# Alternating two heads' products between the partition halves in the recurrence levels of a hybrid attention kernel

## The diff under test

The four or two products of head 0 and those of head 1 no longer follow as two blocks: the loop over the heads is now the innermost, so that the products of the two heads alternate. The waits for both heads' banks stand ahead of the first product. Each head's signal is still raised by its own last product, which is the last but one of the level for head 0. The products, their operands, their number and the banks are the same.

```diff
--- before.py
+++ after.py
@@ -1052,32 +1052,36 @@
                         pe.wait_ge(*sig("k_sum").at((l, p)))
                     d = dec[:, decayed(i) % DECAYS]
                     T = TOK - act_t[0] * P
+                    banks, rs = [level_bank(i, h) for h in range(2)], [slice(64 * h, 64 * h + 64) for h in range(2)]
                     for h in range(2):
-                        bank = level_bank(i, h)
-                        r = slice(64 * h, 64 * h + 64)
                         if 2 * i + h >= 3:
                             pe.wait_ge(*level_read(l, 2 * i + h - 3))
-                        elif i == 0:
-                            pe.wait_ge(*sig("hq").at((l, 1)))
-                        if m <= 64:
-                            for t in act_t:
-                                o = (t - act_t[0]) * P
+                    if i == 0:
+                        pe.wait_ge(*sig("hq").at((l, 1)))
+                    mm = [None, None]
+                    if m <= 64:
+                        for t in act_t:
+                            o = (t - act_t[0]) * P
+                            for h, r in enumerate(rs):
                                 if m == 0:
                                     ks, qs = k_sum[r, p, t * P:(t + 1) * P], hqT[r, p, t * P:(t + 1) * P]
                                 else:
                                     ks, qs = d[r, T + o:T + o + P], d[r, o:o + P]
-                                mm = nc.tensor.matmul(bank[:, t * P:(t + 1) * P], ks, qs, start=True, stop=True)
-                        elif m == 128:
-                            for s in act_t:
-                                t = s + 1 - 2 * (s % 2)
-                                so, to = [(v - act_t[0]) * P for v in (s, t)]
-                                mm = nc.tensor.matmul(bank[:, s * P:(s + 1) * P], d[r, T + so:T + so + P], d[r, to:to + P], start=True, stop=True)
-                        else:
-                            for s in range(2):
-                                for way in range(2):
-                                    mm = nc.tensor.matmul(bank[:, s * SEQ:(s + 1) * SEQ], d[r, 2 * SEQ + way * SEQ + s * P:2 * SEQ + way * SEQ + (s + 1) * P],
-                                                          d[r, way * SEQ:(way + 1) * SEQ], start=(way == 0), stop=(way == 1))
-                        mm.then_inc(*sig("s_ps").did((l, i, h)))
+                                mm[h] = nc.tensor.matmul(banks[h][:, t * P:(t + 1) * P], ks, qs, start=True, stop=True)
+                    elif m == 128:
+                        for s in act_t:
+                            t = s + 1 - 2 * (s % 2)
+                            so, to = [(v - act_t[0]) * P for v in (s, t)]
+                            for h, r in enumerate(rs):
+                                mm[h] = nc.tensor.matmul(banks[h][:, s * P:(s + 1) * P], d[r, T + so:T + so + P], d[r, to:to + P], start=True, stop=True)
+                    else:
+                        for s in range(2):
+                            for way in range(2):
+                                for h, r in enumerate(rs):
+                                    mm[h] = nc.tensor.matmul(banks[h][:, s * SEQ:(s + 1) * SEQ], d[r, 2 * SEQ + way * SEQ + s * P:2 * SEQ + way * SEQ + (s + 1) * P],
+                                                             d[r, way * SEQ:(way + 1) * SEQ], start=(way == 0), stop=(way == 1))
+                    for h in range(2):
+                        mm[h].then_inc(*sig("s_ps").did((l, i, h)))
 
                 def hg_products(p):
```

## The computation

```
# 4 heads of 64 key and 64 value dimensions; g = log of the forget gate
b      = cumsum(g)                                    # over tokens
rel    = exp(b[t] - b[s])  for s <= t, else 0         # per key dimension
scores = sum_d q[t, d] * rel[t, s, d] * k[s, d]
o      = scores @ v  (+ the state carried in from earlier tokens)
# backward: the same on reversed tokens; the two outputs are added
# layer 0 computes context and latent tokens, layer 1 latent tokens only
```

## Where the time went without the edit

| what | value |
|---|---|
| time, median of 3 runs | 1922.48 us (1920.61 to 1923.13) |
| profiled execution | 1921.86 us, span 1920.1 us |
| TensorE matmul busy | 1824.7 us (95%) |
| TensorE weight loads busy | 1465.5 us (76%) |
| VectorE, ScalarE, GpSimd busy | 1243.2 us (65%), 1004.4 us (52%), 97.1 us (5%) |
| granted TensorE clock, mean | 0.977 |
| chain that ended last, share of TensorE | 82% |
| matmuls of the levels m up to 64 (L1069) | 384 records, 97.7 to 929.4 us |

### One profiled run, no edit

The page is one execution under the profiler, slowest core; times in us unless marked ns, Lnnn a source line. Parts: engine busy times, 40 slices in busy tenths (PEclk is TensorE's granted clock), DMA queues, the critical chain, the costliest instruction groups (busy, mean ns, idle before and its releaser), DMA issues.

```text
span 1920.1 us, 25661 instructions
## 1 busy us (share of the span) xinstructions
PE 1824.7 (95%) x9086; PEld 1465.5 (76%) x9086; DVE 1243.2 (65%) x1460; ACT 1004.4 (52%) x1171; POOL 97.1 (5%) x148
## 2 busy tenths in 40 slices
PE   5999999899999999998999889999999999999997
PEld 3888855687888888887756678888888888888886
DVE  2654456544333333653564578998898898989897
ACT  3633345533222222452335467777777777777775
POOL 0254000000000000023200000000000000000000
PEclk9999999999999999998998889999999999999999
DMA  8321156423223222232264459999999999999997
GB/s 303 125 74 47 56 197 223 152 66 106 93 88 110 67 88 92 92 116 66 80 198 154 155 193 376 358 364 330 361 363 369 324 360 367 363 327 363 360 365 261
DMA packets 213164, 410.28 MB, mean 214 GB/s; under 512 B 13761, under 2 KB 62017, under 8 KB 213057
## 3 DMA queue, kind: packets, MB, share of 16 engines
q1 hardware_dynamic: 213056, 408.76, 61.4%
HBM read 407.66 MB, written 1.05 MB: 213 GB/s over the span
## 4 chain that ended last, share of the span: by engine, by line
PE 82%; DVE 7%; issue 5%; ACT 4%; DMA 1%; POOL 1%; ACTq 0%; SPq 0%; DVEq 0%; PEldq 0%
PE acc L789 32%; PE acc L874 18%; PE acc L1121 10%; PE acc L901 2%; PE tmp L923 2%; PE acc L935 2%; PE tmp L1069 2%; PE acc L1240 2%; DVE w_lo L1954 1%; PE acc L999 1%; PE acc L923 1%; PE acc L1021 1%; ACT w_hi L421 1%; PE tmp L783 1%; PE tmp L1100 1%
## 5 line engine op out<-in xcount | busy, mean ns | idle before, releaser
L1954 DVE TENSOR_TENSOR w_lo<-e_raw,w_hi 128x2048 fp32r<-128x2048 f32 (+1 forms) x288 | 601.9, 2111 | 74.4 <-ACT w_hi L1461 74.0
L1461 ACT ACTIVATE w_hi<-e_raw 128x2048 fp32r<-128x2048 f32 (+1 forms) x288 | 508.2, 1773 | 167.6 <-PE acc L789 167.4
L789 PE MATMUL acc<-w_hi,hg_hi 128*128 128x512 f32 x704 | 281.5, 400 | 7.0 <-DVE w_lo L1954 4.5
L789 PE MATMUL acc<-w_hi,hg_lo 128*128 128x512 f32 x704 | 275.9, 392 | 0.0
L789 PE MATMUL acc<-w_lo,hg_hi 128*128 128x512 f32 x704 | 275.2, 391 | 0.0
L424 DVE TENSOR_TENSOR w_lo<-raw,w_hi 128x2048 fp32r<-128x2048 f32 (+2 forms) x68 | 152.8, 2263 | 134.4 <-ACT w_hi L421 133.2
L421 ACT ACTIVATE w_hi<-raw 128x2048 fp32r<-128x2048 f32 (+2 forms) x68 | 125.5, 1868 | 82.2 <-PE acc L874 62.5
L789 PEld LDWEIGHTS acc<-w_hi,hg_hi 128*128 128x128 f32 x704 | 132.9, 189 | 40.0 <-DVE w_lo L1954 7.9
L789 PEld LDWEIGHTS acc<-w_hi,hg_lo 128*128 128x128 f32 x704 | 132.8, 189 | 28.7
L789 PEld LDWEIGHTS acc<-w_lo,hg_hi 128*128 128x128 f32 x704 | 133.1, 189 | 26.1
L874 PE MATMUL acc<-w_hi,hT_hi 128*128 128x512 f32 x368 | 144.8, 393 | 6.5 <-DVE hT_lo L2418 6.5
(11 more groups left out here) (344 smaller groups left out, 2924.2 us busy)
## 6 DMA issues: line engine op xcount, KB each, us to landing
e_raw<-moe_w_gate SPq DMA_DIRECT2D x183, 512.0 KB, 5.9
e_raw<-moe_w_up SPq DMA_DIRECT2D x180, 512.0 KB, 6.1
e_raw<-moe_w_down SPq DMA_DIRECT2D x176, 512.0 KB, 6.1
raw<-w_mod SPq DMA_DIRECT2D x96, 512.0 KB, 4.9
raw<-w_in SPq DMA_DIRECT2D x44, 512.0 KB, 4.6
raw<-ffn_w_gate SPq DMA_DIRECT2D x22, 512.0 KB, 4.0
raw<-ffn_w_up SPq DMA_DIRECT2D x22, 512.0 KB, 5.1
raw<-ffn_w_down SPq DMA_DIRECT2D x20, 512.0 KB, 5.0
```

The source lines that it names most:

```text
L789: mm = nc.tensor.matmul(bank[:, :], st[:, k0 + kk, :], e_moving(wt, q, kk, n0), start=(first and kk == 0 and wt is w_hi and st is st_hi), ...
L1461: ins = nc.scalar.activation(hi, src, ACT.Copy)
L1954: ins = tt(lo, src, hi.bitcast(F32), ALU.subtract)
```

## Expected

TensorE was taken to bound the kernel where the change acts. Savings of 11.5, 3.9 and 5.2 us, together 20.6, less 5 us at waits and 1 to 2 us for weight loads, gave 1908 us, range 1902 to 1918.

## On the chip

Run time stayed within half a per cent, down by 0.34%.

The changed kernel takes 1914.56 us (median of 6 runs, 1910.09 to 1919.61), the kernel before 1921.51 us (6 runs): ratio 0.9966, 95% interval 0.9949 to 0.9982. That is 7.0 us faster, where 14.5 were forecast.

The account below looks back on a forecast made before the run.

Parts of the forecast that it names:

- TensorE bounds the stretch: Level products and input projection follow each other on TensorE, so time saved in products reaches the end except next to waits.
- The second half is nearly free: Attention scores: a pair of 512-column products on different halves takes 1.13 us, one full product alone 1.03.
- In layer 0, 0.64 us for each of 18 levels, 11.5 us: Layer 0's 18 levels: alternating saves 6 slots of 0.107 us each, 0.64 us a level, 11.5 us.
- The term for the widest levels: Widest level: alternating saves 6 slots of 0.215 us, 1.3 us, four times, 5.2 us.
- Layer 1's narrow levels: Layer 1, 8 records a level: alternating saves 2 slots, 0.21 us, 18 times, 3.9 us.
- The give-back: Some four places where heads wait for VectorE to empty a bank lose 5 us; weight loads at 128 columns 1 to 2.
- The strongest way to the other side: Weight loads void alternation; bank waits and later first-head release add about 0.2 us to 40 levels: 1930 us; slower 0.04.

## Looking back

### Why the forecast had the direction right and the size twice too large

**The main cause of what was measured.** Alternating the halves lets TensorE run two products at once throughout a level, where the blocks of four did so only for the last two products of the first head. A level of layer 0 fell from 1.64 to 1.09 us and the widest level from 2.90 to 1.93. Over 18 levels and 4 widest ones that is 18 x 0.55 + 4 x 0.97 = 13.8 us. The narrow levels of layer 1, two products for each head, took 0.65 us before and after. Of the 13.8 us only 7.1 arrive, 6.1 in layer 0 and 1.0 in layer 1. The rest goes at the waits, where TensorE needs a bank that a chain over the other engines empties late. With that chain cut by letting ScalarE split the weight slab before the exponential, the stretches show 11.1 + 2.1 = 13.2 us for alternation, and the medians 11.4 us (1899.79 against 1888.41) in place of 7.0.

**TensorE bounds the stretch, so a saving reaches the end, except next to the waits.** Right, the exception too. In layer 0, three times, the chain leaves TensorE after a level: GpSimd forms differences (2.4 to 3.0 us), ScalarE exponentiates, then splits the slab (1.9 us), VectorE makes the low part (2.3 to 2.8 us) and only then empties the bank that the next level needs. This chain does not shorten when the products do. From where it leaves TensorE to the end of the level behind the wait, the three places took 10.96 + 9.85 + 10.43 = 31.2 us before and 11.57 + 10.92 + 10.54 = 33.0 after. In each place lie two levels that alone would have saved 0.55 us each, 3.3 us in all. So 3.3 us do not arrive and 1.8 come on top: the first head's products now stand behind the wait, and in two of the three places they run at half clock.

**The second half is nearly free once halves alternate.** Right. It was read from the attention scores, where two products of 512 columns on different halves took 1.13 us and a single full product 1.03. In the levels, alternating, the records of the two halves start 6 to 7 ns apart.

**In layer 0, 0.64 us for each of 18 levels, 11.5 us.** The mechanism was right and the size was 0.55 us, 9.9 us in all. The term for the widest levels, four times 1.3 us or 5.2, measured 0.97 each, 3.9. Both rest on the step that failed.

**Layer 1's narrow levels, 0.21 us 18 times, 3.9 us.** This is the step that failed: the forecast took the border between the two heads' blocks to hide one product (two records). It hides two. The second head of a level in layer 1, with two products for each head, had always started 13 ns after the first, so there was nothing to win: 0.65 us before and after. In layer 0 the second head had already started when two products of the first were left, so the level took 6 product times where the forecast counted 7, and alternation brings it to 4. With two products of one head, then two of the other, a level of layer 0 took 1.19 us and the widest 2.03, close to alternation's 1.09 and 1.93. The two levels that the forecast had in hand said it: 16 records in 1.64 us and 8 records in 0.65 leave (1.64 - 0.65) / 4 = 0.25 us for one more product, and 0.65 us then has room for two products in a row, not three. The forecast had priced a record at 0.107 us from a 512-column product instead; at 128 columns records start 0.112 us apart. It also counted 12.6 steps in the widest level from a mean of 3.1 us, and took that for an overlap of one product. One of the two levels in that mean took 3.17 us at a granted clock of 0.92; undisturbed it is 2.90, and (2.90 - 0.4) / 0.215 = 11.6 steps, nearer to the 11 that an overlap of two products leaves than to the 13 of one.

The Trainium skill, page "TensorE: Matmul & The Clock Gate", section "The mechanism", says that TensorE can pull a weight load forward past matmuls in flight when it goes to other rows. The trace agrees: with two products of one half ahead of two of the other, the other half's loads start 13 ns after the first. The same section says that matmuls start strictly in order; here the measurement decides, since the other half's matmul starts 13 ns after the first, before the second product of the first half, and that order costs no more than alternation in layer 1 (0.65 us each).

**The give-back, 5 us in four places, with 1 to 2 us more for the loads.** Near in size, and in part by luck: the stretches lost 13.8 - 7.1 = 6.7 us where 6 to 7 were taken off, but for other reasons. In the changed kernel TensorE waits 8.7 us in layer 0's stretch in place of 3.9 and 7.7 in place of 5.6 in layer 1's; with the exchange on ScalarE the same products waited 0.6 and 1.3 us. Of the 7.0 us of idle time that the changed kernel has more, 3.5 + 2.1 = 5.6 us also came with the two heads' waits moved ahead and the products left in blocks of four. There the time stayed at 1921.10 us against 1921.03, as the busy time fell by 3.2 + 2.7 us at a higher granted clock. There were six places and not four: three in layer 0 and three in layer 1, where the third showed before only as a level of 1.24 us in place of 0.65, its second head starting late. Half clock behind the waits was no term of the forecast. How the loss divides between the shorter products, the early waits and the clock was not separated. No cost of weight loads was seen: at full clock, after a first step of 0.21 us, the 16 records start in pairs about 0.112 us apart.

**The strongest way to the other side: loads hold the products back, and both heads' early waits and the first head's later release cost 0.2 us a level.** None of it happened. With the waits alone moved ahead the kernel kept its time, as said. The first head is not released later: the record that raises its signal starts 884 ns after the level's first in blocks of four and in alternation, and 437 and 436 ns in layer 1.

### What to carry to other kernels

Here products that use different halves of the partitions overlapped on TensorE, and they did not have to alternate one by one: with two products of one half ahead of two of the other a level took 1.19 us against 1.09 alternating, with four ahead of four 1.64. Before pricing a reordering, compare two group sizes of the same product; the difference gives the price of one product, and the rest shows how much overlap is there already. Then follow the chain where it leaves the engine that is to become faster, and ask whether that part shortens: here letting ScalarE split the next weight slab before the exponential that it used to do first was worth 21 us by itself, three times the change.

### What the runs showed that was not expected

- Two waiting products of one half do not block the other half: with 16 records in blocks of four the second half's first record starts at 555 ns, 6 ns behind the fifth record of the first half, and runs beside its last four. When only two products of one half wait, the other half starts 13 ns after the first.
- The slab's split ahead of the exponential on ScalarE, with the products in blocks of four, took the kernel from 1921.03 to 1899.79 us. Besides the waits it removed the half-clock stretches behind them in layer 0: the granted clock of layer 0's stretch rose from 0.95 to 1.00, and busy time fell from 102.35 to 95.90 us with the same products in the same order.
- In the changed kernel a level behind a wait took 2.08 us at half clock and 1.16 where the clock had held at first, and the projection group behind it 4.16 us against 2.95 in an undisturbed place. In the kernel before, waits of 2.2, 1.1 and 0.6 us were each followed by a stretch at half clock; with the waits ahead and the blocks left, two of three waits of 1.8 to 3.3 us were followed by full clock. What decides it stays open.
